# Four places instead of two for the expert layer's first bias, loaded behind weight loads

## Chip, core and metric

The kernel runs on one core of a Trainium2 chip. The metric is the device time of one execution in microseconds (us); the times of several executions are given as their median.

## What is computed

One decoder layer on 1024 tokens of width 1024: a normalisation and a token mixer (conv, spatial gating, RG-LRU) with a projection, then a mixture of experts, then a last normalisation. The change lies in the mixture of experts. Each token goes to 4 of 32 experts, and an expert computes this (from the reference, cut):

```
def clamped_swiglu_expert(xb, w1, b1, w2, b2):
    hgu = xb @ w1 + b1
    g, u = jnp.split(hgu, 2, axis=-1)
    g = jnp.minimum(g, SWIGLU_LIMIT)
    u = jnp.clip(u, -SWIGLU_LIMIT, SWIGLU_LIMIT)
    return ((u + 1.0) * (g * jax.nn.sigmoid(SWIGLU_ALPHA * g))) @ w2 + b2
```

All is float32; `w1` is 1024x2048 and `w2` 1024x1024 for each expert, `b1` has 2048 values.

## The kernel before

**Passes.** The expert loop runs over passes `p`. A pass takes one expert and either one block of up to 128 tokens (called a **single** pass here, `nb == 1`) or that block and a half block of 64 more (a **double** pass, `nb == 2`). The same body is written out for both.

**Units.** The 12 MB of weights of an expert come as 12 units of 1 MB (128 partitions x 4 x 512 float32). Units 0 to 7 are `w1`, two to a chunk `ch` of 512 columns; chunk 0 is the first half of g, 1 the first half of u, 2 the second half of g, 3 the second half of u. Units 8 to 11 are `w2`. Each unit goes through four engines in turn:

- SyncE issues its transfer into one of six raw places (three in `rawA`, three in `rawB`): `w_unit`. It issues unit `w` of the loop (6 to 17; 12 to 17 are units 0 to 5 of the next pass) after the wait `lo_count(p, w - 6)`, the end of VectorE's work on the unit that was in that place.
- ScalarE rounds it into `whi` (`hi`, line 1013), in one of four places.
- VectorE subtracts and gets the remainder `wlo` (`lo`, line 1505), which frees the raw place.
- TensorE multiplies (lines 1927 to 1929 for the block, 1924 and 1925 for the half block).

In step `v` of a pass ScalarE and VectorE work on unit `v + 3`, TensorE on unit `v`. So units 0 to 2 of a pass have been split by the end of the pass before.

**Between the units.** After a chunk of `w1`, VectorE adds the bias (`bias`, lines 1544 and 1549): chunk 0 in step 2, chunk 1 in step 4, chunk 2 in step 6, chunk 3 in step 8, each ahead of that step's `lo`. This raises the semaphore `e_t` by 2 for every chunk. The hidden values are turned over on TensorE (line 1943), and rounded and subtracted as the units are (`HTh` line 1083, `HTl` line 1591). TensorE needs `HTl` for unit 8. It also turns over the next pass's tokens (line 1903), which GpSimd has gathered (line 698).

**The bias rows.** SyncE also loads `b1`, in four chunks of 512 columns for all partitions (256 KB each: `b1_chunk`, line 568), into a tile `b1s` with two places, chunk `ch` in place `ch % 2`. A chunk may be loaded when the bias add of the chunk two before it is done, which SyncE waits for on `e_t`. SyncE carries out its instructions in the order written, so whatever is written behind such a wait waits too.

Of the kernel before, what the change touches and what calls it, by code (L numbers as in the profile page):

```python
# [19 lines left out]
P = 128  # L20
BANK = 512


def decoder_kernel(nc, x, c, norm1_g, norm2_g, w_ada, b_ada, w_in, conv_a_w, sgu_w, sgu_b, sgu_ln_g,
                   sgu_ln_b, conv_c_w, conv_c_b, gate_w, gate_b, lam, mix_g, w_out, router_w,
                   router_b, w1, b1, w2, b2, final_g, out):
    f32, f32r, bf16 = mybir.dt.float32, mybir.dt.float32r, mybir.dt.bfloat16
    i32, u32 = mybir.dt.int32, mybir.dt.uint32
    ALU, ACT, AX = mybir.AluOpType, mybir.ActivationFunctionType, mybir.AxisListType
    ds = bass.ds  # L30
# [14 lines left out]
    HB = P // 2  # L45
# [23 lines left out]
    with ctx:  # L69
        def sb(name, shape, dt, where=ctx):  # L70
            return where.enter_context(nc.sbuf_tensor(name, shape, dt))

        def sem(name):
            return ctx.enter_context(nc.semaphore(name))
# [116 lines left out]
        held = ExitStack()  # L191
        rawB = sb("rawB", [P, 3, UNIT], f32, held)
        whi3 = sb("whi3", [P, KU, BANK], f32r, held)
        wlo3 = sb("wlo3", [P, KU, BANK], f32r, held)
        b1s = sb("b1s", [P, 2, BANK], f32, held)
        back = ExitStack()
        xg = sb("xg", [P, 2, D], f32, back)
        xTh = sb("xTh", [P, KT, P], f32r, back)
# [23 lines left out]
        bk = [ctx.enter_context(nc.psum_tensor(f"bank{i}", [P, BANK], f32)) for i in range(8)]  # L222
# [94 lines left out]
        e_t = sem("e_t")  # L317
# [117 lines left out]
        def lo_count(p, v):  # L435

            return e_lo, 12 * p + v + 1
# [12 lines left out]
        def _(eng):  # L450
# [114 lines left out]

            def b1_chunk(e, ch):
                col = (ch % 2) * FF + (ch // 2) * BANK
                eng.dma_start(b1s[:, ch % 2, :], b1[0, ds(e, 1), col:col + BANK].to_broadcast([P, BANK]))\
                   .then_inc(e_b1[ch % 2], 16)


# [1 line left out]
            eng.wait_ge(s_o, 6 * TT)  # L573
            for v in range(6):
                w_unit(0, v)
            for ch in range(2):
                b1_chunk(0, ch)

            eng.wait_ge(s_g0, TT)
# [21 lines left out]
            with eng.Fori(0, NPASS // GROUP) as g:  # L601
                live = eng.value_load(pass_tab[0:1, ds(2 * GROUP * g + 1, 1)], min_val=0, max_val=2)
                with eng.If(live > 0):
                    with eng.Fori(0, GROUP) as i:
                        p = GROUP * g + i
                        nb = eng.value_load(pass_tab[0:1, ds(2 * p + 1, 1)], min_val=0, max_val=2)
                        with eng.If(nb > 0):
                            ex = eng.value_load(pass_tab[0:1, ds(2 * p, 1)], min_val=0, max_val=E - 1)
                            en = eng.value_load(pass_tab[0:1, ds(2 * p + 2, 1)], min_val=0, max_val=E - 1)
                            for w in range(6, 18):  # L610

                                eng.wait_ge(*lo_count(p, w - 6))
                                w_unit(ex if w < 12 else en, w % 12)
                                if w in (7, 9):
                                    ch = (w - 3) // 2
                                    eng.wait_ge(e_t, 8 * p + 2 * (ch - 2) + 2)
                                    b1_chunk(ex, ch)
                                if w in (11, 13):
                                    ch = (w - 11) // 2
                                    eng.wait_ge(e_t, 8 * p + 2 * (ch + 2) + 2)  # L620
                                    b1_chunk(en, ch)

            eng.wait_ge(e_end, 3)
# [512 lines left out]
        def _(dve):  # L1136
            V = nc.vector
# [91 lines left out]
            for b in range(TT // 2):  # L1229
                z, w = Z_AT[b], W_AT[b]  # L1230
# [301 lines left out]
            def body(p, nb):  # L1532
                nbn = dve.value_load(pass_tab[0:1, ds(2 * p + 3, 1)], min_val=0, max_val=2)
                inc = 3 - nb
                at = lambda i, blk: 2 * i + (blk + 1) * inc
                blocks = range(nb)

                def bias(ch, blk):

                    dst = (u_sb if ch % 2 else g_sb)[0:rows_of(blk), blk, :]  # L1540
                    if blk == 0:
                        dve.wait_ge(e_main, 8 * p + at(ch, blk))
                        dve.wait_ge(e_b1[ch % 2], 32 * p + 16 * (ch // 2 + 1))
                        V.tensor_tensor(dst, bk[2 * (ch % 2)][:, :], b1s[:, ch % 2, :], ALU.add).then_inc(e_t, inc)
                    else:
                        dve.wait_ge(e_fold, 6 * p + 6 + ch + 1)
                        V.tensor_tensor(dst, bk[2 * (ch % 2) + 1][0:HB, :], fold[:, ch % 2, :], ALU.add).then_inc(e_fsum, 1)
                        dve.wait_ge(e_fsum, 6 * p + 6 + ch + 1)
                        V.tensor_tensor(dst, dst, b1s[0:HB, ch % 2, :], ALU.add).then_inc(e_t, inc)
                    dve.wait_ge(e_t, 8 * p + at(ch, blk))  # L1550

                def y_sum(ch):

                    dve.wait_ge(e_free, p + 1)
                    dve.wait_ge(e_fold, 6 * p + 6 + 4 + ch + 1)
                    V.tensor_tensor(y_sb[0:HB, 1, BANK * ch:BANK * ch + BANK], bk[2 * ch + 1][0:HB, :],
                                    fold[:, ch, :], ALU.add).then_inc(e_fsum, 1)

                if nb == 1:
                    dve.wait_ge(e_fsum, 6 * p + 6)  # L1560
                    dve.sem_inc(e_fsum, 6)
                for v in range(12):
                    i = v // 4
                    if v in (2, 6):
                        for blk in blocks:
                            if i:
                                dve.wait_ge(e_H, 4 * p + at(0, blk))
                            bias(2 * i, blk)
                            g = g_sb[0:rows_of(blk), blk, :]
                            V.tensor_scalar(g, g, LIMIT, None, ALU.min).then_inc(e_g, inc)  # L1570
                    if v in (3, 7):
                        for blk in blocks:
                            n = rows_of(blk)
                            dve.wait_ge(e_th, 4 * p + at(i, blk))
                            V.scalar_tensor_tensor(g_sb[0:n, blk, :], th[0:n, blk, :], 1.0, g_sb[0:n, blk, :],
                                                   ALU.add, ALU.mult).then_inc(e_gs, inc)
                    if v in (4, 8):
                        i -= 1
                        for blk in blocks:
                            n = rows_of(blk)  # L1580
                            bias(2 * i + 1, blk)
                            V.tensor_scalar(u_sb[0:n, blk, :], u_sb[0:n, blk, :], LIMIT, -LIMIT, ALU.min,
                                            ALU.max).then_inc(e_u, inc)
                            dve.wait_ge(e_u, 4 * p + at(i, blk))
                            dve.wait_ge(e_gs, 4 * p + at(i, blk))
                            V.scalar_tensor_tensor(u_sb[0:n, blk, :], u_sb[0:n, blk, :], 1.0, g_sb[0:n, blk, :],
                                                   ALU.add, ALU.mult).then_inc(e_H, inc)
                    if v in (7, 9):
                        i = 0 if v == 7 else 1
                        dve.wait_ge(e_hth, 4 * p + at(i, 0))  # L1590
                        V.tensor_tensor(HTl[:, 4 * i:4 * i + 4, :], bk[6][:, :].rearrange("p (k s) -> p k s", s=P),  # L1591
                                        HTh[:, 4 * i:4 * i + 4, :].bitcast(f32), ALU.subtract).then_inc(e_htl, inc)
                        if nb == 2:
                            dve.wait_ge(e_hth, 4 * p + at(i, 1))
                            V.tensor_tensor(HTb[:, 4 * i:4 * i + 4, HB:P],
                                            bk[7][:, 256 * i:256 * i + 256].rearrange("p (k s) -> p k s", s=HB),
                                            HTb[:, 4 * i:4 * i + 4, 0:HB].bitcast(f32), ALU.subtract)\
                                .then_inc(e_htl, inc)
                    if v == 10:
                        x_lo(p + 1, 0)  # L1600
                    if v == 11:
                        if nb == 2:
                            y_sum(0)
                        with dve.If(nbn == 2):
                            x_lo(p + 1, 1)
                        with dve.If(nbn < 2):
                            dve.wait_ge(e_xtl, 4 * p + 6)
                            dve.sem_inc(e_xtl, 2)
                    lo(p, v + 3)
                if nb == 2:  # L1610
                    y_sum(1)

            with dve.Fori(0, NPASS // GROUP) as g:
                live = dve.value_load(pass_tab[0:1, ds(2 * GROUP * g + 1, 1)], min_val=0, max_val=2)
                with dve.If(live > 0):
                    with dve.Fori(0, GROUP) as i:
                        p = GROUP * g + i
# [404 lines left out]
```

## Time and profile before

| | |
|---|---|
| time, median of 3 | 2594.24 us (2592.13 to 2598.91) |
| the profiled execution's own time | 2588.83 us |
| its span, first to last instruction | 2586.8 us |
| TensorE busy | 2231.9 us, 86% |
| VectorE busy | 1803.9 us, 70% |
| ScalarE busy | 1294.2 us, 50% |
| mean granted TensorE clock | 0.923 of full |
| moved by transfers | 627.73 MB, 243 GB/s over the span |

How to read it: the busy shares are averages over a front part of some 700 us and an expert loop of some 1820 us, which have different limits. The loop's rows are read one pass at a time below.

### The profile page before, as it was taken

What the parts mean: (1) busy time and instruction counts of PE and PEld (TensorE: products, weight loads), DVE (VectorE), ACT (ScalarE), POOL (GpSimd) and SP (SyncE); (2) the same over time, 40 slices, a digit from 0 to 9 for tenths busy, and PEclk for the clock granted to TensorE, in tenths of its full rate; (3) what the DMA queues carried; (4) which work ended last, traced back from release to release, by engine and by line L of the source; (5) the groups of instructions that cost most, each with busy time, mean ns of one, the idle gap of its engine ahead of it and who ended that gap; (6) DMA issues with size and microseconds to landing.
All of it is one profiled execution on the core that took longest, in us unless ns stands there. A gap on an engine that the chain in (4) does not pass through costs nothing. (4 is left out here: it accounts for less than half of the span.)

```text
span 2586.8 us, 32795 instructions
## 1 busy us (share of the span) xinstructions
PE 2231.9 (86%) x9500; PEld 1712.6 (66%) x9501; DVE 1803.9 (70%) x1745; ACT 1294.2 (50%) x1220; POOL 467.9 (18%) x365
## 2 busy tenths in 40 slices
PE   5988796976598989899899989989988989999980
PEld 2655355764376867687678778768867777788760
DVE  4553314445297778778887888788788787878785
ACT  2334313122265565555655555655565555655662
POOL 1000000003411231212211311221131131111313
PEclk8998897975599999999999999999999999999995
DMA  8221231345398898987997997999799897977997
GB/s 260 83 68 49 80 98 50 116 138 200 116 313 289 277 295 293 305 271 233 347 292 261 289 313 239 318 334 300 257 294 310 287 324 252 312 254 256 311 350 269
DMA packets 320766, 627.73 MB, mean 243 GB/s; under 512 B 26214, under 2 KB 37478, under 8 KB 320730
## 3 DMA queue, kind: packets, MB, share of 16 engines
q1 hardware_dynamic: 302890, 576.03, 63.5%
q0 software_dynamic: 15520, 47.01, 9.6%
q10 hardware_dynamic: 2320, 4.21, 0.4%
q8 instruction: 22, 0.36, 0.1%
q14 instruction: 14, 0.11, 0.0%
HBM read 586.10 MB, written 41.09 MB: 242 GB/s over the span
## 5 line engine op out<-in xcount | busy, mean ns | idle before, releaser
L1505 DVE TENSOR_TENSOR wlo<-rawA,whi 128x2048 fp32r<-128x2048 f32 x219 | 500.5, 2288 | 162.7 <-ACT whi L1013 161.7
L1505 DVE TENSOR_TENSOR wlo<-rawB,whi 128x2048 fp32r<-128x2048 f32 x216 | 491.7, 2286 | 149.3 <-ACT whi L1013 149.3
L1013 ACT ACTIVATE whi<-rawA 128x2048 fp32r<-128x2048 f32 x219 | 417.9, 1913 | 203.0 <-DMA rawA<-in_expert_w_dram 103.9
L1927 PE MATMUL bank<-whi,xTh 128*128 128x512 f32 x1152 | 461.4, 401 | 25.8 <-DVE wlo L1505 21.8
L1013 ACT ACTIVATE whi<-rawB 128x2048 fp32r<-128x2048 f32 x216 | 408.5, 1910 | 124.2 <-ACTq L1067 44.1
L1929 PE MATMUL bank<-whi,xTl 128*128 128x512 f32 x1152 | 455.6, 395 | 0.0
L1928 PE MATMUL bank<-wlo,xTh 128*128 128x512 f32 x1152 | 455.1, 395 | 0.0
L428 POOL DMA_INDIRECT acc_d<-y_sb,idx_s x52 | 98.6, 1895 | 1330.3 <-ACT y_sb L1108 1244.5
L1927 PE MATMUL bank<-whi,HTh 128*128 128x512 f32 x576 | 249.0, 432 | 88.6 <-DVE HTl L1591 88.6
L1927 PEld LDWEIGHTS bank<-whi,xTh 128*128 128x128 f32 x1152 | 217.0, 188 | 86.2 <-DVE wlo L1505 17.9
L1929 PEld LDWEIGHTS bank<-whi,xTl 128*128 128x128 f32 x1152 | 217.3, 189 | 51.3
L1928 PEld LDWEIGHTS bank<-wlo,xTh 128*128 128x128 f32 x1152 | 217.6, 189 | 48.1
L1928 PE MATMUL bank<-wlo,HTh 128*128 128x512 f32 x576 | 238.8, 415 | 0.0
L1929 PE MATMUL bank<-whi,HTl 128*128 128x512 f32 x576 | 238.4, 414 | 0.0
L1925 PE MATMUL bank<-wlo,xTb 128*128 128x512 f32 x512 | 202.2, 395 | 0.0
L1924 PE MATMUL bank<-whi,xTb 128*128 128x512 f32 x512 | 202.1, 395 | 0.0
L1927 PEld LDWEIGHTS bank<-whi,HTh 128*128 128x128 f32 x576 | 116.0, 201 | 118.9 <-issue 92.8
L1029 ACT ACTIVATE fold<-bank 64x512 f32<-64x512 f32 x96 | 57.1, 595 | 182.1 <-PE bank L1925 181.8
L1929 PEld LDWEIGHTS bank<-whi,HTl 128*128 128x128 f32 x576 | 115.7, 201 | 28.5
L1928 PEld LDWEIGHTS bank<-wlo,HTh 128*128 128x128 f32 x576 | 116.4, 202 | 24.2
L698 POOL DMA_INDIRECT xg<-h_d,idx_g x54 | 118.9, 2201 | 35.2 <-POOL idx_g L729 29.7
L1660 PE MATMUL bank<-rawA,ccol 128*1 128x512 f32 (+1 forms) x160 | 84.1, 684 | 46.2 <-ACT ssq L894 18.4
(278 smaller groups left out, 3261.9 us busy)
## 6 DMA issues: line engine op xcount, KB each, us to landing
rawA<-in_expert_w_dram SPq DMA_DIRECT2D x219, 1024.0 KB, 8.4
rawB<-in_expert_w_dram SPq DMA_DIRECT2D x219, 1024.0 KB, 10.2
b1s<-in_expert_b_dram SPq DMA_DIRECT2D x146, 256.0 KB, 4.9
rawA<-in_w_ada_dram SPq DMA_DIRECT2D x24, 1024.0 KB, 5.5
h_d<-T SPq DMA_DIRECT2D x9, 512.0 KB, 2.9
rawA<-in_w_in_dram SPq DMA_DIRECT2D x8, 512.0 KB, 5.9
rawA<-in_w_out_dram SPq DMA_DIRECT2D x4, 1024.0 KB, 5.4
T<-in_x_dram SPq DMA_DIRECT2D x16, 256.0 KB, 2.8
```

Source lines behind the costliest of these rows:

```text
L428: pool.indirect_dma_start(acc_d, bass.IndirectOffsetOnAxis(ap=idx_s[0:n, blk:blk + 1], axis=0), y_sb[0:n, blk, :], None, compute_op=ALU.ad ...
L698: pool.indirect_dma_start(xg[0:n, blk, :], None, h2_d, bass.IndirectOffsetOnAxis(ap=idx_g[0:n, blk:blk + 1], axis=0))\
L1013: A(unit_hi(v), src, ACT.Copy).then_inc(e_hi, 1)
L1029: A(fold[:, n % 2, :], bk[bank][HB:P, :], ACT.Copy).then_inc(e_fold, 1)
L1505: V.tensor_tensor(unit_lo(v), (rawA if v % 6 < 3 else rawB)[:, v % 3, :], unit_hi(v).bitcast(f32), ALU.subtract).then_inc(e_lo, 1)
L1660: last = mm(bk[min(i, 3)][0:m, :], ck.to_broadcast([P, m]), rawA[:, u % 3, BANK * k:BANK * k + BANK], start=h == 0 and k == 0, stop=False)
L1924: mm(dst, ab[:, k0 + k, :], wh, start=first, stop=False)
L1925: last = mm(dst, ab[:, k0 + k, :], wl, start=False, stop=done)
L1927: mm(dst, ah[:, k0 + k, :], wh, start=first, stop=False)
L1928: mm(dst, ah[:, k0 + k, :], wl, start=False, stop=False)
L1929: last = mm(dst, al[:, k0 + k, :], wh, start=False, stop=done)
```

## The change

The tile `b1s` gets four places, one for each chunk, and a chunk no longer shares its place with another. The prologue loads all four chunks of the first expert. In the loop no chunk of the present expert is loaded any more; the four chunks of the next expert are loaded behind units 11, 13, 15 and 17, each after a wait for the bias add of the same chunk in this pass. The bias adds read place `ch` instead of `ch % 2`.

```diff
-        b1s = sb("b1s", [P, 2, BANK], f32, held)
+        b1s = sb("b1s", [P, 4, BANK], f32, held)
...
-                eng.dma_start(b1s[:, ch % 2, :], b1[0, ds(e, 1), col:col + BANK].to_broadcast([P, BANK]))\
+                eng.dma_start(b1s[:, ch, :], b1[0, ds(e, 1), col:col + BANK].to_broadcast([P, BANK]))\
...
-            for ch in range(2):
+            for ch in range(4):
                 b1_chunk(0, ch)
...
                                 eng.wait_ge(*lo_count(p, w - 6))
                                 w_unit(ex if w < 12 else en, w % 12)
-                                if w in (7, 9):
-                                    ch = (w - 3) // 2
-                                    eng.wait_ge(e_t, 8 * p + 2 * (ch - 2) + 2)
-                                    b1_chunk(ex, ch)
-                                if w in (11, 13):
+                                if w in (11, 13, 15, 17):
                                     ch = (w - 11) // 2
-                                    eng.wait_ge(e_t, 8 * p + 2 * (ch + 2) + 2)
+                                    eng.wait_ge(e_t, 8 * p + 2 * ch + 2)
                                     b1_chunk(en, ch)
...
-                        V.tensor_tensor(dst, bk[2 * (ch % 2)][:, :], b1s[:, ch % 2, :], ALU.add).then_inc(e_t, inc)
+                        V.tensor_tensor(dst, bk[2 * (ch % 2)][:, :], b1s[:, ch, :], ALU.add).then_inc(e_t, inc)
```

The half block's bias add changes in the same way. The program of the other engines keeps its order; only SyncE's moves. Its rows near the start of a pass before, from unit 7 to unit 9 and the second bias chunk's wait (`e_lo` is the semaphore of `lo`, `e_t` that of the bias adds; unit 7 is the last of `w1`, and rows at lines 612 and 616 only reckon what to wait for):

```order
L612 REGISTER_ALU
L564 ISA [waits e_lo]
L564 DMA rawA<-in_expert_w1_dram 128x4x512
L616 ISA
L568 ISA [waits e_t]
L568 DMA b1s<-in_expert_b1_dram 128x512
L612 REGISTER_ALU
L564 ISA [waits e_lo]
L564 DMA rawA<-in_expert_w2_dram 128x4x512
L612 REGISTER_ALU
L564 ISA [waits e_lo]
L564 DMA rawB<-in_expert_w2_dram 128x4x512
```

The same stretch in the changed kernel, units 7 to 10:

```order
L612 REGISTER_ALU
L564 ISA [waits e_lo]
L564 DMA rawA<-in_expert_w1_dram 128x4x512
L612 REGISTER_ALU
L564 ISA [waits e_lo]
L564 DMA rawA<-in_expert_w2_dram 128x4x512
L612 REGISTER_ALU
L564 ISA [waits e_lo]
L564 DMA rawB<-in_expert_w2_dram 128x4x512
L612 REGISTER_ALU
L564 ISA [waits e_lo]
L564 DMA rawB<-in_expert_w2_dram 128x4x512
```

The wait for `e_t` and the load behind it have gone from between units 7 and 8, and unit 10 has moved up behind unit 9; the first such wait now stands behind unit 11.

The last rows of a pass before, units 14 to 17:

```order
L612 REGISTER_ALU
L564 ISA [waits e_lo]
L564 DMA rawA<-in_expert_w1_dram 128x4x512
L612 REGISTER_ALU
L564 ISA [waits e_lo]
L564 DMA rawB<-in_expert_w1_dram 128x4x512
L612 REGISTER_ALU
L564 ISA [waits e_lo]
L564 DMA rawB<-in_expert_w1_dram 128x4x512
L612 REGISTER_ALU
L564 ISA [waits e_lo]
L564 DMA rawB<-in_expert_w1_dram 128x4x512
```

and in the changed kernel, units 15 to 17:

```order
L616 REGISTER_ALU
L568 ISA [waits e_t]
L568 DMA b1s<-in_expert_b1_dram 128x512
L612 REGISTER_ALU
L564 ISA [waits e_lo]
L564 DMA rawB<-in_expert_w1_dram 128x4x512
L612 REGISTER_ALU
L564 ISA [waits e_lo]
L564 DMA rawB<-in_expert_w1_dram 128x4x512
L616 REGISTER_ALU
L568 ISA [waits e_t]
L568 DMA b1s<-in_expert_b1_dram 128x512
```

A bias chunk with its wait now stands between units 15 and 16 and another behind unit 17, where there was none.

## Rows read from the trace of the kernel before

**Rows 1.** The page, part 1: busy us (share of the span) and instructions.
```profile
PE 2231.9 (86%) x9500; PEld 1712.6 (66%) x9501; DVE 1803.9 (70%) x1745; ACT 1294.2 (50%) x1220; POOL 467.9 (18%) x365
```

**Rows 2.** Instructions on tile b1s: duration in ns (min/median/max), first and last start.
```profile
L1544 DVE TENSOR_TENSOR g_sb<-bank,b1s x72: 675/684/686, 703.9 to 2508.0; 128x512 f32<-128x512 f32 x72
L1549 DVE TENSOR_TENSOR g_sb<-g_sb,b1s x32: 682/684/686, 746.2 to 2371.9; 64x512 f32<-64x512 f32 x32
```

**Rows 3.** Stretches: us, PE, PEld, DVE, ACT, POOL busy, PEclk, DMA share, GB/s.
```profile
1374.00:1434.00 60.00, 58.59 (x264) 47.07 (x263) 47.89 (x49) 34.77 (x32) 9.52 (x8) 1.00 0.75 249
1434.00:1474.00 40.00, 35.47 (x154) 28.24 (x153) 35.60 (x29) 26.92 (x20) 11.76 (x8) 0.96 0.96 341
1474.00:1521.00 47.00, 39.40 (x172) 31.08 (x171) 37.12 (x30) 25.71 (x20) 11.80 (x8) 0.93 1.03 340
...
1682.00:1724.00 42.00, 38.21 (x166) 30.46 (x165) 35.98 (x29) 26.92 (x20) 10.98 (x8) 0.96 1.06 353
```

**Rows 4.** Waits of SyncE's queue: us in total, times, longest us.
```profile
SPq L568 <- DVE g_sb L1544: 418.5, 40, 27.4
...
SPq L568 <- DVE u_sb L1544: 185.1, 40, 5.3
```

**Rows 5.** SyncE in order of time, around the start of a single pass.
```profile
1435.21 0.34 SPq L568 DMA_DIRECT2D b1s<-in_expert_b_dram  x1
1435.81 0.37 SPq L564 DMA_DIRECT2D rawA<-in_expert_w_dram  x1
```

**Rows 6.** VectorE in order of time, the same stretch.
```profile
1421.91 2.29 DVE L1505 TENSOR_TENSOR wlo<-rawA,whi 128x2048 fp32r<-128x2048 f32 x1 [2.60 <-ACT whi L1013]
...
1434.35 0.68 DVE L1544 TENSOR_TENSOR g_sb<-bank,b1s 128x512 f32<-128x512 f32 x1
```

**Rows 7.** ScalarE in order of time: unit 8 of that pass.
```profile
1443.65 1.92 ACT L1013 ACTIVATE whi<-rawA 128x2048 fp32r<-128x2048 f32 x1 [3.75 <-DMA rawA<-in_expert_w_dram]
```

**Rows 8.** Waits of the whole run: us in total, times, longest us.
```profile
ACT whi L1013 <- DMA rawA<-in_expert_w_dram: 103.9, 29, 6.4
...
PE bank L1927 <- DVE HTl L1591: 88.6, 20, 8.2
...
ACT whi L1013 <- DMA rawB<-in_expert_w_dram: 17.3, 21, 1.3
```

**Rows 9.** VectorE in order of time: the remainder of unit 8 in four single passes.
```profile
1445.61 2.29 DVE L1505 TENSOR_TENSOR wlo<-rawA,whi 128x2048 fp32r<-128x2048 f32 x1 [0.92 <-ACT whi L1013]
...
1489.74 2.29 DVE L1505 TENSOR_TENSOR wlo<-rawA,whi 128x2048 fp32r<-128x2048 f32 x1 [4.76 <-ACT whi L1013]
...
1694.51 2.29 DVE L1505 TENSOR_TENSOR wlo<-rawA,whi 128x2048 fp32r<-128x2048 f32 x1 [1.65 <-ACT whi L1013]
...
2200.02 2.29 DVE L1505 TENSOR_TENSOR wlo<-rawA,whi 128x2048 fp32r<-128x2048 f32 x1 [2.08 <-ACT whi L1013]
```

**Rows 10.** Stretches, columns as in the third group: ahead of unit 8's landing, and behind it.
```profile
1425.00:1436.00 11.00, 9.59 (x42) 7.33 (x41) 5.96 (x5) 6.42 (x5) 6.44 (x5) 1.00 0.45 72
...
1444.00:1471.00 27.00, 24.04 (x104) 19.37 (x103) 22.90 (x19) 19.53 (x16) 3.15 (x3) 0.94 1.04 375
```

**Rows 11.** TensorE in order of time: the first products of unit 8, two single passes.
```profile
1452.58 0.47 PE L1927 MATMUL bank<-whi,HTh 128*128 128x512 f32 x1 [2.96 <-DVE HTl L1591]
...
1496.72 0.77 PE L1927 MATMUL bank<-whi,HTh 128*128 128x512 f32 x1 [6.80 <-DVE HTl L1591]
1497.28 0.63 PE L1928 MATMUL bank<-wlo,HTh 128*128 128x512 f32 x1
1497.71 0.63 PE L1929 MATMUL bank<-whi,HTl 128*128 128x512 f32 x1
```

**Rows 12.** Issue to landing: all weight transfers; then two gathers with their starts.
```profile
DMA to landing us min/median/max: 5.9/9.2/15.6
...
L698 POOL DMA_INDIRECT xg<-h_d,idx_g x2: 2210/2580/2949, 1473.4 to 1475.9; - x2
...
DMA to landing us min/median/max: 9.1/10.3/11.4
```

More of the change, by code:

```diff
@@ L1548, in bias @@
                         dve.wait_ge(e_fsum, 6 * p + 6 + ch + 1)
-                        V.tensor_tensor(dst, dst, b1s[0:HB, ch % 2, :], ALU.add).then_inc(e_t, inc)
+                        V.tensor_tensor(dst, dst, b1s[0:HB, ch, :], ALU.add).then_inc(e_t, inc)
                     dve.wait_ge(e_t, 8 * p + at(ch, blk))
```

## The prediction, made before the changed kernel ran

> **What bounds the kernel now.** The page first: TensorE is busy 86% of the span and VectorE 70% [rows 1]. That is a mean over unlike stages, so next the bias adds: 2 x 72 of the block are 36 passes of four, and 2 x 32 of the half block are 16 double passes, which leaves 20 single ones [rows 2]. Then the loop cut at the first bias add of each pass. A double pass of 60 us has TensorE busy 58.6 us at full clock, and transfers run at 249 GB/s: TensorE bounds it, with room in the transfers. A single pass takes 40 to 47 us. TensorE is busy 35 to 39 us of it at 0.93 to 0.96 of its clock, VectorE 36 to 37, and transfers run at 340 to 353 GB/s [rows 3]. Here three resources lie close together, and it matters which wait ends last.
>
> SyncE's queue spends its time at line 568, the load of a bias chunk: four rows of waits for bias adds, 1211.9 us together, of which the largest and the smallest are shown [rows 4]. These waits stand ahead of weight loads. How long one holds them back is seen at the start of a single pass. VectorE finished with the place that unit 8 wants at 1421.91 + 2.29 = 1424.2 us, but the bias add that SyncE waits for began at 1434.35 [rows 6], so the bias chunk went out at 1435.21 and unit 8 at 1435.81: 11.6 us late [rows 5]. In the 11 us before, transfers ran at 72 GB/s; afterwards they ran for 27 us at 375 GB/s [rows 10]. The gap has to be caught up with.
>
> Who waits for that: ScalarE, which needs unit 8, sat idle 3.75 us until it landed at 1443.65 [rows 7]. Over the run ScalarE waits 103.9 + 17.3 = 121.2 us for weights in 50 waits [rows 8]. They lie in units 7, 8 and 9 of single passes, with hardly any exception. VectorE feels a part: the remainder of unit 8 began 0.92, 4.76, 1.65 and 2.08 us late in four passes [rows 9]. VectorE is what counts, because behind this remainder stand, in the order written, the bias add of chunk 2, two more remainders and `HTl`, and TensorE waits for `HTl` ahead of unit 8: 2.96 us in the pass with 0.92, 6.80 in the one with 4.76 [rows 11]. Both differences are 2.04 us, so the late weights come through to TensorE in full.
>
> **The change, part by part.**
>
> *Unit 8 leaves the bias add behind.* In this pass it is issued at about 1424.5 instead of 1435.8, and unit 10 no longer waits for the second bias add. Is it early enough? The fastest weight transfer takes 5.9 us from issue to landing, the median one 9.2 [rows 12], so unit 8 lands at 1430.4 to 1433.7, while ScalarE can take it at 1443.65 - 3.75 = 1439.9 [rows 7]. There are 6 to 9 us to spare.
>
> *What each pass gets back.* I went through VectorE's order of time and took, for each remainder whose rounding had waited for a transfer, its own idle time. There are 20 single passes in 11 runs between double passes:
> - 7 passes that follow a double one and precede a single one: 0.6 to 0.9 us each, 5.2 together (first row of the group).
> - 6 passes that follow a single one and precede a double one: 4.4 to 6.1 us, 30.0 together (second row). They gather for two blocks and come when the transfers are still catching up.
> - 3 passes that follow a single one and precede a single one or the end: 6.5 together (third row).
> - 3 lone ones: 7.4 together (fourth row), and the first pass of all, 0.2 [rows 9].
>
> The sum is 49.3 us. A second way gives the same: TensorE waited 88.6 us for `HTl` in 20 waits, 4.43 each [rows 8]; freed of late weights such a wait is 2.04 [rows 11], so 88.6 - 20 x 2.04 = 47.8 us.
>
> *What is left of late weights.* A gather and a scatter still run beside the weights. In the pass from 1474 the transfers moved 340 GB/s x 47 us = 16.0 MB, in the one ahead 13.6 MB: 29.6 MB for the pair, which at the 375 GB/s of [rows 10] take 79 us, and the pair took 87 and would take 81.3 after the change. So the transfers just keep up even without a lead, and the 11 us freed ahead of the run give them one: 11 us x (353 - 72) GB/s = 3.1 MB, or 9 us [rows 3, 10]. I leave 3 us of the 49.3 for stray late units, mostly in the six passes with two gathers. Bounds: 0, and half of the 49.3.
>
> *The clock.* After the wait of 6.80 us the products of unit 8 come every 0.43 us (1497.28 to 1497.71) [rows 11], which is the 1.2 GHz level; ten at that spacing instead of 0.23 cost 2 us. Most of it is covered by the wait for the second half of the hidden values; 0.5 to 0.8 us a pass is not. After a wait of about 2 us the clock may not fall at all. The trace has no such case at this place, so this is worth 0 to 19 x 0.8 = 15 us, and I take 3, nearer the lower end because the wait of 2.96 us was followed by a slow stretch too.
>
> *Loads that move.* The number of bias loads in the loop stays at four a pass. Their waits name the bias add of the same chunk, which VectorE does ahead of the remainder of units 5, 7, 9 and 11, and SyncE has just waited for that remainder. So the four new waits are over when reached. In the prologue two more chunks go out ahead of the loads for the router's tables, about 0.5 MB or 1.4 us at 375 GB/s. What they delay is the load of the second bias and two stores; the chain to the first pass goes through VectorE's slot table and GpSimd's scatters, so nothing. Uncovered it would be 1.4 us. VectorE's adds read another address and cost the same 0.68 us. GpSimd's queue passes nothing new.
>
> *Sum.* -49.3 + 3 - 3 = -49 us. Against the profiled execution (2588.8 us) that makes 2540; that execution was 5.4 us under the median, so against the median of 2594.2 it is **2545 us**.
>
> **Rivals.**
>
> *The transfers themselves are the bound in single passes (20%).* For it: they move 340 to 353 GB/s over whole single passes, with a busy share of 0.96 to 1.06 [rows 3]. If 353 is all that a whole pass can have, the pair takes 29.6 MB / 353 = 83.9 us, 3.1 less than 87, if the lead of 9 us does not help because the six places are used up at once. Five such pairs give 15 us, two triples about 6, four lone ones half of their 7: some 25 us in all, so 2569. Against it: 375 GB/s over 27 us, and the lead. By the Trainium skill (page "DMA: Bandwidth & Descriptors", section Specifications) the memory gives one core about 358 GB/s; the 375 of this trace are above that. By that rule the pair would need 82.7 us, and this rival would stand at about 2566.
>
> *The wait is covered anyway (6%).* TensorE is near its limit in single passes, or ScalarE then waits for a free `whi` place in place of the transfer. For it: TensorE busy 39.4 of 47 us. Against it: the equal 2.04 us of [rows 11]. Time 2594.
>
> *Gathers come late (6%), slower.* Weights now go out steadily, and the gathers of the next pass's tokens share the transfer engines with them. Of two gathers issued at 1473.4 and 1475.9 the later took up to 11.4 us [rows 12], so it landed at 1487.3. TensorE had turned its tokens over by 1496.72 - 6.80 = 1489.9 [rows 11], at most 2.6 us later. The mechanism decides from the point where a gather is late by those 2.6 us, the 2.04 us of `HTl` wait behind it, and the gain itself. If steady weights doubled the 11.4 us, this would be 11.4 - 2.6 - 2.0 = 6.8 us in each of the nine passes with two gathers (six, and three lone ones), 61 us, less 49 gained: 2606. Against it: these gathers already ran in a stretch full of weights that were catching up, which the change thins out.
>
> *More clock comes back (8%).* All 19 passes keep the full clock: 15 us instead of 3, so 2533.
>
> **Numbers.** My forecast, 2545 with its own range of 2535 to 2560, has 60%. With the parts of the bandwidth rival up to 2572 and of the clock rival, 2533 to 2573 holds 8 in 10. Changes under 0.3% (8 us) cannot be told from none here. Faster: forecast, bandwidth and clock, 88%; same 6%; slower 6%.
>
> **What would show it.** Right: unit 8 goes out within 1 us of the end of the remainder that frees its place; ScalarE's 121 us of waits for weights fall below 15; TensorE's 88.6 us for `HTl` fall to about 40; single passes last 38 to 42 us and double ones stay at 60 to 62; SyncE's waits at line 568 vanish and stand at line 564. Wrong: ScalarE still waits for units 7 to 9 (bandwidth); TensorE waits for a gather ahead of line 1903; the `HTl` waits stay above 60 us though ScalarE waits no more.

## The result

| | before | changed |
|---|---|---|
| time, median (4 runs each) | 2593.41 us | 2530.66 us (2527.35 to 2535.36) |
| profiled execution's own time | 2588.83 us | 2527.35 us |
| its span | 2586.8 us | 2525.4 us |
| mean granted TensorE clock | 0.923 | 0.935 |

The ratio is 0.9755, with a 95% interval of 0.9734 to 0.9777: 62.7 us faster. The forecast was 2545 us with a range of 2533 to 2573, so the gain was underestimated by 14 us, and the time lies 2.3 us below the range.

The changed kernel's lines are numbered four lower: `hi` is 1009, `lo` 1501, the bias adds 1540 and 1545, the products 1923 to 1925, `HTl` 1587. Its row of busy time, to compare with [rows 1]:

```profile
PE 2215.4 (88%) x9500; PEld 1696.9 (67%) x9501; DVE 1801.6 (71%) x1745; ACT 1290.5 (51%) x1220; POOL 473.4 (19%) x365
```

The same work is done, in less time, and TensorE is even 16 us less busy, since more of its products run at full clock. Two waits of the whole run, TensorE's for `HTl` and SyncE's for the remainders (us in total, times, longest):

```profile
PE bank L1923 <- DVE HTl L1587: 38.0, 20, 2.4
```

```profile
SPq L564 <- DVE wlo L1501: 1233.4, 380, 16.4
```

TensorE's waits for `HTl` have fallen from 88.6 us [rows 8] to 38.0 us in the same 20 waits. SyncE waits no more for a bias add at line 568; what it waits for now is the remainder that frees a raw place. What ScalarE's rounding waited for (idle us, times):

```profile
  PE bank L1921: 117.7, 68
  ACTq L1063: 37.8, 20
...
  DMA rawB<-in_expert_w_dram: 22.1, 10
...
  DMA rawA<-in_expert_w_dram: 4.7, 5
```

Its 121.2 us for weights are 26.8 now. SyncE in order of time, ahead of the same single pass as [rows 5], then VectorE, for [rows 6]:

```profile
1391.28 11.58 SPq L564 DMA_DIRECT2D rawA<-in_expert_w_dram  x3
1409.89 0.37 SPq L564 DMA_DIRECT2D rawB<-in_expert_w_dram  x1
```

```profile
1400.03 2.29 DVE L1501 TENSOR_TENSOR wlo<-rawA,whi 128x2048 fp32r<-128x2048 f32 x1 [2.60 <-ACT whi L1009]
...
1411.85 0.68 DVE L1540 TENSOR_TENSOR g_sb<-bank,b1s 128x512 f32<-128x512 f32 x1
```

The third issue of the first row is unit 8; it ended at 1391.28 + 11.58 = 1402.86, within 0.6 us of the remainder that freed its place (1402.32), and 9 us ahead of the bias add it used to wait for. The stretches of [rows 3] and [rows 10] in the changed kernel (same columns):

```profile
1352.00:1411.00 59.00, 58.22 (x262) 46.84 (x261) 47.19 (x49) 34.78 (x32) 9.41 (x8) 1.00 0.78 253
1411.00:1450.00 39.00, 34.50 (x155) 27.31 (x155) 35.85 (x29) 26.69 (x21) 12.12 (x8) 1.00 1.01 360
1450.00:1492.00 42.00, 39.29 (x174) 30.98 (x173) 37.28 (x30) 25.59 (x20) 11.02 (x8) 0.96 1.04 331
1651.00:1691.00 40.00, 37.95 (x164) 30.19 (x163) 35.58 (x29) 26.68 (x20) 10.93 (x8) 0.96 1.05 355
1402.00:1411.00 9.00, 8.22 (x35) 6.32 (x34) 4.48 (x4) 6.24 (x4) 5.93 (x4) 1.00 0.83 196
```

Ahead of the pass transfers moved 72 GB/s over 11 us; now they move 196 over the last 9 us, and the first single pass runs at full clock.

From the times of the first bias add of each pass, all 36 passes of both traces can be set side by side. "VectorE idle" is its idle time behind late weights, "slow products" are starts of 512-column products 0.38 to 0.48 us apart in place of 0.23.

| passes | us before | us changed | saved | of it VectorE idle | slow products |
|---|---|---|---|---|---|
| 7 first of a run of single ones | 280.8 | 273.8 | 7.0 | 5.1 | 39 to 7 |
| 6 ahead of a double one | 277.6 | 244.6 | 33.0 | 29.1 | 46 to 14 |
| 2 inside a run | 83.2 | 79.1 | 4.1 | 3.6 | 13 to 5 |
| 3 lone ones | 130.3 | 121.0 | 9.3 | 7.3 | 23 to 0 |
| the first and the last, with the end | 134.8 | 131.3 | 3.4 | 3.2 | 10 to 7 |
| 16 double ones | 976.3 | 969.8 | 6.5 | 0 | 0 to 2 |
| all | 1883.0 | 1819.7 | 63.3 | 48.4 | 131 to 35 |

The prologue was 1.8 us longer, which leaves the 61.4 us by which the spans differ. The two further chunks in it are not shown to cost that: up to the first bias add the changed kernel's trace takes 705.7 us, the traces of seven variants with the same four chunks 702.7 to 704.7, and those of the kernel before and of three variants with two chunks 701.9 to 704.9. Of the 63.3, 48.4 are VectorE's idle time, 6.5 lie in double passes, and about 8.4 in single passes beyond that idle time.

### The profile page after: what moved, and what is told of

Read it like the earlier page. It is cut to its first block and busy times, and to the rows that moved or that the text cites. A ratio compares the mean times of both kernels' runs of the same rounds, so it can differ in the third digit from the quotient of the medians.

```text
span 2525.4 us, 32797 instructions
## 1 busy us (share of the span) xinstructions
PE 2215.4 (88%) x9500; PEld 1696.9 (67%) x9501; DVE 1801.6 (71%) x1745; ACT 1290.5 (51%) x1220; POOL 473.4 (19%) x365
## 5 line engine op out<-in xcount | busy, mean ns | idle before, releaser
L1923 PE MATMUL bank<-whi,HTh 128*128 128x512 f32 x576 | 238.6, 414 | 38.0 <-DVE HTl L1587 38.0
L1925 PE MATMUL bank<-whi,HTl 128*128 128x512 f32 x576 | 230.3, 400 | 0.0
L1924 PE MATMUL bank<-wlo,HTh 128*128 128x512 f32 x576 | 230.3, 400 | 0.0
L1923 PEld LDWEIGHTS bank<-whi,HTh 128*128 128x128 f32 x576 | 109.9, 191 | 66.5 <-issue 42.2
L1925 PEld LDWEIGHTS bank<-whi,HTl 128*128 128x128 f32 x576 | 110.4, 192 | 26.3
L1924 PEld LDWEIGHTS bank<-wlo,HTh 128*128 128x128 f32 x576 | 110.5, 192 | 22.5
```

The costliest lines, as they stand in the source:

```text
L1923: mm(dst, ah[:, k0 + k, :], wh, start=first, stop=False)
L1924: mm(dst, ah[:, k0 + k, :], wl, start=False, stop=False)
L1925: last = mm(dst, al[:, k0 + k, :], wh, start=False, stop=done)
```

## The experiments

Two questions: which of the removed waits made the gain, and where do the 14 us come from that the forecast did not have? The numbers for groups of passes below are taken as in the table above, from one trace of each variant. Times of the kernel before differ between chips (2585 to 2592 us below), so each result is told as its ratio to the kernel before on the same chip.

**1. Unit 8 held back again.**

```diff
                                 eng.wait_ge(*lo_count(p, w - 6))
+                                if w == 8:
+                                    eng.wait_ge(e_t, 8 * p + 2)
                                 w_unit(ex if w < 12 else en, w % 12)
```

> The changed kernel with one wait put back: unit 8 is loaded only after the bias add of chunk 0, as in the kernel before; units 10, 12 and 14 stay free. Theory (late unit 8 makes the idle time of single passes): most of the 62.7 us goes back, 2575 to 2595 us, and ScalarE's waits for weights return to over 90 us, TensorE's waits for HTl to about 85 us. Rival (each of the four waits costs its share, by the time it held SyncE): a quarter goes back, about 2547 us. Rival (the transfers are the bound): no change from the changed kernel, 2531 us.

Measured: 2567.45 us, ratio 0.9903 (0.9881 to 0.9925). 38 of the 62.7 us went back, less than my theory and more than a quarter. The waits missed as well: 87.1 us for weights where over 90 was said, and 68.0 for `HTl` where about 85 was said.

**2. The other three held back, unit 8 free.**

```diff
-                                if w in (11, 13, 15, 17):
-                                    ch = (w - 11) // 2
+                                if w in (9, 11, 13):
+                                    ch = (w - 7) // 2
                                     eng.wait_ge(e_t, 8 * p + 2 * ch + 2)
+                                    if w == 9:
+                                        b1_chunk(en, 0)
                                     b1_chunk(en, ch)
```

> The changed kernel with the other three waits put back: units 10, 12 and 14 are loaded only behind the bias adds of chunks 1, 2 and 3, with the next expert's chunks loaded there; unit 8 is free. Theory: these units had slack, so the time stays within 5 us of the changed kernel, 2528 to 2537 us, and the double passes stay at their new length. Rival (shares by SyncE's time): three quarters go back, about 2578 us.

Measured: 2562.61 us, ratio 0.9886 (0.9869 to 0.9902), 33 us back. Theory and rival both missed the time: unit 10 and those behind it have no slack to give. That the double passes stay at their new length held (970.1 us). The traces say where. In experiment 1 ScalarE in order of time, first in the pass that begins a run of single ones, then in the next one:

```profile
1429.83 1.92 ACT L1011 ACTIVATE whi<-rawA 128x2048 fp32r<-128x2048 f32 x1 [1.65 <-DMA rawA<-in_expert_w_dram]
...
1469.17 1.91 ACT L1011 ACTIVATE whi<-rawA 128x2048 fp32r<-128x2048 f32 x1 [3.85 <-DMA rawA<-in_expert_w_dram]
1475.20 1.91 ACT L1011 ACTIVATE whi<-rawA 128x2048 fp32r<-128x2048 f32 x1 [4.11 <-DMA rawA<-in_expert_w_dram]
```

With one hold the first pass waits less than before, and VectorE not at all: the seven first passes keep 6.3 of their 7.0 us. The six passes ahead of a double one keep 4.4 of 33.0. In experiment 2 it is 5.6 of 7.0 and 3.5 of 33.0, and VectorE's remainder of unit 8 there shows it:

```profile
1476.41 2.29 DVE L1503 TENSOR_TENSOR wlo<-rawA,whi 128x2048 fp32r<-128x2048 f32 x1 [5.24 <-ACT whi L1011]
```

That is as late as in [rows 9]. So a hold costs little in the pass that begins the run. It costs transfer time that is missing in the second single pass. The number of gathers does not decide this: the three lone passes gather for two blocks and keep 8.7 and 8.5 of their 9.3 us, while the two passes inside a run gather for one and keep nothing (84.9 and 86.5 us, 83.2 before). Either hold alone uses up nearly all of the lead, and the two together, 38 and 33 us, come to more than the 62.7.

**3. The lead measured: 1 MB more to transfer in each pass** (the tile `b1x` is added too; nothing reads it).

```diff
                                     b1_chunk(en, ch)
+                                    if w == 11:
+                                        eng.wait_ge(s_brows, 16 * (4 * p + 1))
+                                    eng.dma_start(b1x[:, ch, :], b1[0, ds(en, 1), 0:BANK].to_broadcast([P, BANK]))\
+                                       .then_inc(s_brows, 16)
```

> The changed kernel with each bias load doubled into a tile that nothing reads: 1 MB more per pass, some 2.8 us of transfer time, at the same places in SyncE's order. Theory (in single passes the transfers only just keep up and live on the lead from the double pass ahead): the first single pass of a run stays at 38.9 to 40 us, but the second and third ones lose the lead and wait again, 2 to 5 us in each of 9 passes; in all 2545 to 2560 us where the changed kernel has 2531, HTl waits 50 to 65 us. Rival (the change only removed a late issue, and transfers have room): within 3 us of 2531.

Measured: 2555.01 us, ratio 0.9863 (0.9842 to 0.9884), and TensorE's and ScalarE's waits:

```profile
PE bank L1928 <- DVE HTl L1592: 55.4, 20, 5.1
...
ACT whi L1014 <- DMA rawA<-in_expert_w_dram: 40.6, 19, 4.5
...
ACT whi L1014 <- DMA rawB<-in_expert_w_dram: 20.5, 11, 4.7
```

This is within what the theory gave for the time and for `HTl`: the first passes of a run stay as in the changed kernel (274.5 us against 273.8), the six ahead of a double one take 268.1 against 244.6, 3.9 us longer each. The two inside a run are only 1.0 us longer each, where 2 to 5 was said. No issue was late here by a bias add: SyncE has no wait for one. So the pace of the transfers bounds a run of single passes once its lead is used up, and the changed kernel escapes that by starting the run ahead.

**4. All four waits back, four places kept** (the edits of 1 and 2 together).

> The changed kernel with its four places, but with all four waits back: unit 8 behind the bias add of chunk 0, units 10, 12 and 14 behind those of chunks 1, 2 and 3. Theory (the places alone do nothing, the waits are all of it): 0.998 to 1.002 of the kernel before, ACT waits for weights about 120 us. Rival (part of the gain came from the bias loads being a pass ahead, or fewer bytes at the wrong moment): 0.99 or less.

Measured: 2583.84 us, ratio 0.9966 (0.9953 to 0.998). Neither number was met: 9 us of the gain stay by the ratio, in a kernel in which the loads of the weights wait for the same bias adds as before. So the waits make about 54 of the 63 us. Where the 9 us lie stays open, as the profiled execution was the slowest of the six (2588.08 us), and its loop is only 0.6 us shorter than before: the three lone passes are 7.8 us shorter, but the seven first ones 7.9 longer. In six of the first passes VectorE now waits 0.8 to 1.6 us for unit 10, which two bias chunks stand ahead of where it was one.

**5. Two places, the loads behind the same four units.**

```diff
-                                if w in (7, 9):
-                                    ch = (w - 3) // 2
+                                if w in (11, 13):
+                                    ch = (w - 7) // 2
                                     eng.wait_ge(e_t, 8 * p + 2 * (ch - 2) + 2)
                                     b1_chunk(ex, ch)
-                                if w in (11, 13):
-                                    ch = (w - 11) // 2
+                                if w in (15, 17):
+                                    ch = (w - 15) // 2
```

> The kernel before with two places kept, and only the order of SyncE changed: chunks 2 and 3 of this pass are loaded behind units 11 and 13, chunks 0 and 1 of the next behind units 15 and 17. Each wait names the bias add that frees the place, and that add comes ahead of the remainder which SyncE has just waited for. Theory (only where SyncE's waits stand matters): 2531 us, within 5. The chunk for the third bias add then arrives about 3 to 6 us after unit 5's place is free, ahead of its use some 13 us later in a single pass. Rival (the two further places are needed): the third bias add waits for its chunk and 2560 us or more results.

Measured: 2584.92 us, ratio 0.9982 (0.9973 to 0.9992), 10 runs. My theory missed and the rival held: the order alone brings next to nothing. The wait has moved from the weights to the bias, as VectorE's rows show (waits of the run; then order of time, the third bias add in the pass ahead of a double one):

```profile
DVE g_sb L1544 <- DMA b1s<-in_expert_b_dram: 47.0, 17, 6.3
```

```profile
1486.42 0.69 DVE L1544 TENSOR_TENSOR g_sb<-bank,b1s 128x512 f32<-128x512 f32 x1 [5.74 <-DMA b1s<-in_expert_b_dram]
```

The chunk issued behind unit 11 lands only after this pass has come to need it. With four places it is issued a pass ahead and this does not matter: the third and fourth place are needed.

**6 and 7. TensorE kept busy where it waits for `HTl`**, in the kernel before and in the changed one.

```diff
                     if v == 7:
                         x_transpose(p + 1, 0)
+                        if nb == 1:
+                            for _ in range(9):
+                                mm(bk[7][:, 0:P], ident[:, :], ident[:, :], start=True, stop=True)
```

> The kernel before with nine extra products of 128 columns (float32, into a bank that single passes don't use) in each single pass, where TensorE would wait for HTl. They add nothing to the output. They should take about 2 us, which is less than the shortest such wait (2.96 us). Theory (the clock's fall in this wait cost part of what the change gained beyond VectorE's idle time): the slow products after the wait, 131 before, fall to under 60, and the time by 3 to 10 us, to 2583 to 2590 us. Rival (the slow products are covered): time unchanged within 2 us, or longer if the extra work delays unit 8.

> The changed kernel with the same nine extra products in single passes. The wait left for HTl is 1.9 us on average, so they about fill it. Theory: the 35 slow products left disappear, and the time falls by 0 to 3 us, to 2528 to 2531 us. Rival (the extra products are longer than the wait): some 0.3 us longer in each of 20 passes, 2537 us.

Measured: in the kernel before 2588.68 us, ratio 1.0016 (1.0006 to 1.0025): slightly slower. The theory missed here: 99 slow products are left where under 60 was said, and no time was gained. The 39 slow products of first passes are gone, and those passes are still 0.3 us longer each. This does not show that the clock is worth nothing: VectorE's idle time behind late weights rose in the same seven passes, from 5.1 to 9.6 us, more than the 2.3 us that they are longer. Why unit 8 comes later there stays open. In the changed kernel 2523.06 us, ratio 0.9755 (0.9739 to 0.9771), no different from it. The trace there has 2 slow products in place of 35, and between its first bias add and the end it is 3.3 us shorter; the ratio cannot tell 3 us from nothing. The five single passes in which 33 of the 35 stood are 2.3 us shorter together, 0.3 to 0.9 us each. Its rows, TensorE in order of time, in the pass that begins a run, show what limits the worth of the clock:

```profile
1425.56 2.17 PE L1973 MATMUL bank<-ident 128*128 128x128 f32 x18
1427.67 0.47 PE L1923 MATMUL bank<-whi,HTh 128*128 128x512 f32 x1
...
1431.69 0.55 PE L1939 MATMUL bank<-ident,u_sb 128*128 128x128 f32 x3 [0.98 <-DVE u_sb L1582]
```

The nine products (18 records) fill the wait. At full clock TensorE is done with unit 8 sooner and then waits 0.98 us for the second half of the hidden values.

**8 and 9. A register read moved out of the head of a pass**, before and changed. ScalarE, VectorE and TensorE read the next pass's number of blocks at the head of a pass and use it near its end.

```diff
-                nbn = act.value_load(pass_tab[0:1, ds(2 * p + 3, 1)], min_val=0, max_val=2)
...
                 for v in range(12):
+                    if v == 10:
+                        nbn = act.value_load(pass_tab[0:1, ds(2 * p + 3, 1)], min_val=0, max_val=2)
```

> The kernel before, with one register read moved: each of ScalarE, VectorE and TensorE reads the number of blocks of the next pass from SBUF at the head of a pass; here they read it in step 9 or 10, just ahead of its use. On ScalarE this read took up to 1.08 us in passes behind a double one, 19.3 us over 35 passes, against 12.3 us in the changed kernel. Theory (that read stands on the path at a pass's head, and its fall is the 6.5 us that the double passes gained without any late weights): the double passes get shorter by 0.4 us or more each, the time falls by 7 to 20 us, to 2573 to 2586 us. Rival (the read is covered): within 3 us of 2593.

> The changed kernel with the same register read moved into step 9 or 10. Theory: the head of each pass loses the read (0.28 to 0.6 us, and what goes with it) on ScalarE's path, the double passes get shorter, and the time falls by 5 to 15 us, to 2516 to 2526 us. Rival (covered): 2531 us within 3.

Measured: in the kernel before 2571.55 us, ratio 0.9942 (0.9926 to 0.9959), 15 us faster. ScalarE's waits for weights (97.0 us for `rawA`) and TensorE's for `HTl` (84.3 us) are nearly as before; the double passes are 13.5 us shorter. In the changed kernel 2517.38 us, ratio 0.9734 (0.9718 to 0.9751), which beats the kernel before; against the changed kernel's own 0.9755 (0.9734 to 0.9777) the 5 us are not told from none, though its trace is 7.2 us shorter from the first bias add to the end. With the read moved, the double passes take 962.8 us in the one and 962.2 in the other, so that of the 6.5 us between the two kernels 0.6 are left.

The path shows in the pass of [rows 5]. ScalarE's first rounding at its head, then TensorE's first product that waits for it through VectorE, before:

```profile
1427.99 3.71 ACT L1013 ACTIVATE whi<-rawB 128x2048 fp32r<-128x2048 f32 x2 [2.43 <-ACTq L1067]
```

```profile
1432.29 0.50 PE L1927 MATMUL bank<-whi,xTh 128*128 128x512 f32 x1 [1.41 <-DVE wlo L1505]
```

and changed:

```profile
1405.48 3.72 ACT L1009 ACTIVATE whi<-rawB 128x2048 fp32r<-128x2048 f32 x2 [1.81 <-ACTq L1063]
```

```profile
1409.78 0.50 PE L1923 MATMUL bank<-whi,xTh 128*128 128x512 f32 x1 [0.78 <-DVE wlo L1501]
```

Both waits are 0.6 us shorter. Over the 16 double passes TensorE sits idle 15.1 us before, 8.5 in the changed kernel, and 2.2 and 1.1 with the read moved. Since the read was moved on three engines at once, the share of each is not shown. The read itself on ScalarE (ns, shortest, median, longest), before and changed:

```profile
L1061 ACTq TENSOR_LOAD <-pass_tab x36: 273/278/1081, 689.4 to 2485.3; - x36
```

```profile
L1057 ACTq TENSOR_LOAD <-pass_tab x36: 273/278/597, 691.6 to 2426.9; - x36
```

The long ones stand behind double passes, where GpSimd has just issued a scatter; over the 16 heads behind a double pass the read takes 0.88 us in the mean before and 0.44 in the changed kernel. Experiments 1 and 2 tell what shortens them:

```profile
L1059 ACTq TENSOR_LOAD <-pass_tab x36: 273/278/1076, 689.4 to 2466.6; - x36
```

```profile
L1059 ACTq TENSOR_LOAD <-pass_tab x36: 271/278/572, 688.7 to 2464.3; - x36
```

With unit 8 held (first row) they are as long as before, and the double passes too (976.4 us); with unit 8 under way at that moment (second row) both are short (970.1 us). The other traces agree: with unit 8 held the double passes take 976.2 and 976.3 us (experiments 4 and 6), with unit 8 free 969.7 (experiments 3, 5 and 7).

**10. Both together**, the late read and the extra products, in the changed kernel.

> The changed kernel with both additions: the register read moved into step 9 or 10, and nine extra products in single passes (they add nothing to the output). Theory: they act in different places, so their gains add up: 3 us for the clock and 5 us for the read on top of the changed kernel, a ratio of 0.972 to the kernel before. Rival (both end in the same wait): 0.9734, as the read alone.

Measured: 2521.87 us, ratio 0.9733 (0.9718 to 0.9748), the rival's number. The extra products add nothing to the late read that the ratio shows.

## Why the prediction was right or wrong

**The mechanism of the late weights was right.** Unit 8 waited for a bias add, its place had long been free, the late weights came through ScalarE and VectorE to TensorE's wait for `HTl`. The two sums for VectorE's idle time, 49.3 and 47.8 us, stand against 48.4 measured, and the `HTl` waits fell to 38.0 us where about 40 was said. Single passes take 38.9 to 42.0 us (38 to 42 said). The four new waits are over when SyncE reaches them, as said. The time fell below the range by two other terms.

**Double passes: 0 us forecast, 6.5 measured.** This is the step that failed. I took them to be bound by TensorE and to stay as they were. They end, however, with ScalarE starting the next pass, and the register read at its head shrank from up to 1.08 to 0.6 us or less. The prediction never priced the head of a pass; of the 60 us of the first row of [rows 3] TensorE is idle 1.41 us, and all of it stands there. Experiment 2 shows that this gain has nothing to do with late weights, and experiments 8 and 9 that it goes when the read is moved.

**The clock: 3 us forecast, 8 measured.** This term was mis-sized. From the first product of unit 8 to the turning of the second half of the hidden values TensorE has the same 12 products in every single pass. At full clock this takes 4.02 us, of which the last 0.97 are a wait for VectorE. In order of time, the changed kernel's pass that begins a run:

```profile
1429.07 0.47 PE L1923 MATMUL bank<-whi,HTh 128*128 128x512 f32 x1 [1.95 <-DVE HTl L1587]
...
1433.09 0.66 PE L1939 MATMUL bank<-ident,u_sb 128*128 128x128 f32 x4 [0.97 <-DVE u_sb L1582]
```

So a lower clock is covered for 0.97 us and costs from there on. In the pass of the second row of [rows 11] the same stretch took 4.80 us before (1496.72 to 1501.52, without a wait at its end). There TensorE now has:

```profile
1468.01 0.47 PE L1923 MATMUL bank<-whi,HTh 128*128 128x512 f32 x1 [1.95 <-DVE HTl L1587]
...
1468.55 0.40 PE L1925 MATMUL bank<-whi,HTl 128*128 128x512 f32 x1
...
1469.57 0.63 PE L1925 MATMUL bank<-whi,HTl 128*128 128x512 f32 x1
1469.99 0.63 PE L1923 MATMUL bank<-whi,HTh 128*128 128x512 f32 x1
...
1472.43 0.60 PE L1939 MATMUL bank<-ident,u_sb 128*128 128x128 f32 x4
```

The wait is 4.85 us shorter. The clock still falls, but after four products and not at the first, so the stretch takes 4.42 us, and by its end the gain has grown to 5.2 us. Over the 20 single passes the stretch takes 90.5 us before and 82.5 in the changed kernel: 8.0 of the 8.4 us that the table leaves beyond VectorE's idle time. That is 0.4 us a pass, inside the 0 to 0.8 of the prediction; what was too low is the total, as 96 slow products went and the clock stayed up in 15 of the 20 passes. The 2.3 us that experiment 7 got from the last 33 slow products in single passes are of the same size, though its ratio does not resolve them. Not all slow products cost: in experiment 9 three of the seven first passes have 7 or 8 of them, and all but one of the seven take 39.0 us.

**Stray late units: 3 us forecast, 0.9 measured.** ScalarE still waits 26.8 us for weights, over the 15 that I named as a bound. VectorE hardly feels it, as it is mostly still busy with the unit before. ScalarE in order of time, in the pass from 1450.8 us:

```profile
1462.24 1.92 ACT L1009 ACTIVATE whi<-rawB 128x2048 fp32r<-128x2048 f32 x1 [4.11 <-DMA rawB<-in_expert_w_dram]
```

**"The transfers just keep up even without a lead" was wrong**, though it cost no microsecond. I worked it out from the 375 GB/s of a burst. Experiments 1 and 2, in which the lead is half gone, and 3, in which more has to be moved, show that without it the second single pass of a run takes nearly as long as before (the six ahead of a double one 273.2, 274.1 and 268.1 us, 277.6 before). The rival of the transfers as bound had the right resource and was wrong on the lead. By the Trainium skill (page "DMA: Bandwidth & Descriptors", section Specifications) the memory gives one core about 358 GB/s. The changed kernel's trace is near it over whole single passes, 360, 331 and 355 GB/s, while the burst of [rows 10], 375 over 27 us, lies above it. By that figure the pair of the prediction takes an estimated 82.7 us, more than the 81.3 that it would have, so it needs a lead. The 2566 us that I gave this rival by that figure was added up wrong: a pair then gains 4.3 us in place of 3.1, and with five pairs and the two triples and lone ones besides the rival comes to some 2560.

**The other rivals.** In the loop TensorE waited for a gather once, for 0.5 us, so the slower case fell. The clock rival, 2533 us, came nearest to the time, but not by the full clock in all 19 passes.

The sum of the misses: 6.5 for the double passes, 5.4 for the clock and what lies beside it, and 2.1 for stray units, 14.0 us in the loop, less 1.8 for the prologue. That these 12.2 and the 14.3 us between forecast and median come near each other is in part chance: the profiled executions, from which the terms are taken, lie 4.6 and 3.3 us under their medians. Either of the first two misses alone is more than the 2.3 us by which the time left the range.

## To carry to other kernels

A wait in a queue that issues transfers costs all that is queued behind it; look at what the wait protects, and give it a place of its own if it is small (here 4 KB per partition). Where stages alternate between a compute-bound and a transfer-bound kind, what counts is the lead at the end of the former, so one delay anywhere in the queue can undo the gain a stage later. Price the head and the tail of each loop body too: moving a register read away from there, on three engines, was worth 15 us in the kernel before, and no weight was late for it.

## What the runs showed of the hardware

- A register read from SBUF took 0.28 us as a rule, and 1.08 us beside a scatter that had just been issued while no weights were moving; with a weight transfer under way it took 0.6 or less. Why the transfer shortens it stays open; that the bytes of the scatter then move only after the read was seen in the traces (in the five heads looked at), and not tested apart.
- The clock fell after TensorE had waited 1.95 us for `HTl`, a few products into the work, in five of the 20 single passes of the changed kernel (33 of its 35 slow products), and not in others with a wait of the same length.
- With a 256 KB transfer issued behind 1 MB transfers VectorE waited up to 6.3 us for it (experiment 5), although by an estimate from the 375 GB/s of [rows 10] its bytes take 0.7 us.
